# Moving sixteen row steps from the gate-matrix stage into the second selection, with a dense product every five groups

## The diff under test

The second selection takes seven row steps after a head, not five (seven of the eight heads), and seven, not five, between the last head and the first one-hot. The gate-matrix stage takes two row steps for every four groups, not three. The stage thus starts at step 167, not 151, and ends at step 199 in both. In the stage a dense product comes before every five groups, not six, so 13 of its 14 products lie between groups, not 11, and one, not three, comes after the last group. ScalarE's exponentials and Gelus for the first 128 row steps (`own_acts(0)`) move from behind the last head into the fifth, since step 152, which reads them, now comes earlier.

```diff
-AFTER_LATE = AFTER_OUT + 40
-AFTER_HOTS = AFTER_LATE + 48
+AFTER_LATE = AFTER_OUT + 7 * HEADS
+AFTER_HOTS = AFTER_LATE + 32
 def after_hot(b):
-    return AFTER_LATE + 3 * b + 3
+    return AFTER_LATE + 2 * b + 2
@@ TensorE
             for m in range(PER + 2, 2 * PER):
                 dense(m)
-                for q in range(6 * (m - PER - 2), min(6 * (m - PER - 1), TP // 4)):
+                for q in range(5 * (m - PER - 2), min(5 * (m - PER - 1), TP // 4)):
                     one_hots(q)
@@ ScalarE, for each head of the second selection
                 hidden(2 * hd)
                 hidden(2 * hd + 1)
                 pairs.step(2)
+                if hd == 4:
+                    own_acts(0)
...
-            own_acts(0)
             hidden(PER)
@@ ScalarE, gates_out(q)
-                if q % 6 == 0:
-                    hidden(PER + 2 + q // 6)
+                if q % 5 == 0:
+                    hidden(PER + 2 + q // 5)
...
-            for m in range(PER + 13, 2 * PER):
+            for m in range(PER + 15, 2 * PER):
                 hidden(m)
@@ VectorE
             for hd in range(HEADS):
                 head(hd, 1)
                 if hd < HEADS - 1:
-                    steps(AFTER_OUT + 5 * hd + 5)
+                    steps(AFTER_OUT + 7 * hd + 7)
```

## What the kernel has to compute

```python
q = (xt @ w_q).reshape(-1, 8, 2, 128)
s = einsum('nhkd,hkmd->nhkm', q, keys)
top_s, top_i = top_k(s, 16)
comb = top_s[:, :, 0, :, None] + top_s[:, :, 1, None, :]     # 256 candidates per head
best_s, best_j = top_k(comb, 16)                             # 16 of 256, expert = its pair of keys
gate = softmax(best_s)                                       # 128 experts per token, of 16384
act = gelu(einsum('nd,nkd->nk', x, u_tab[expert]))
out = einsum('nk,nkd->nd', gate * act, v_tab[expert])        # D = 2048
```

## Where the time went without the edit

| what | value |
|---|---|
| median of 3 runs | 3964.98 us (3960.78 to 3965.38) |
| profiled execution | 3963.89 us, span 3962.1 us |
| TensorE busy | 3700.1 us (93%) |
| VectorE busy | 2459.1 us (62%) |
| ScalarE busy | 411.8 us (10%) |
| mean DMA rate | 317 GB/s |
| second selection | about 1880 to 2104 us of the span |
| gate-matrix stage | about 2104 to 2327 us of the span |

### Its profile

How to read it: one execution, slowest core, us unless ns; L and a number is a source line. 1 busy time by engine, 2 the same in 40 slices (tenths; PEclk the granted TensorE clock), 3 DMA queues, 4 the chain that set the end, 5 groups by cost and what they waited for, 6 DMA issues and landing times.

```text
span 3962.1 us, 51206 instructions
## 1 busy us (share of the span) xinstructions
PE 3700.1 (93%) x21387; PEld 3127.0 (79%) x21387; DVE 2459.1 (62%) x4010; ACT 411.8 (10%) x1087; POOL 752.1 (19%) x627
## 2 busy tenths in 40 slices
PE   6899999999997999989995779999999999999998
PEld 4677777777786888877885668888888888888887
DVE  2409930012389998776888857666666666666665
ACT  1010011011000001101004730000000000000000
POOL 1000000000000222232333324322222222222220
PEclk9899999999998999999997889999999999999999
DMA  9565445465354778997887999999999999999996
GB/s 326 215 252 188 163 143 213 171 253 212 118 196 145 261 279 329 421 385 288 317 333 282 362 331 417 421 421 421 421 421 421 419 394 421 421 421 421 421 400 247
DMA packets 207213, 1256.81 MB, mean 317 GB/s; under 512 B 20183, under 2 KB 56015, under 8 KB 56694
## 3 DMA queue, kind: packets, MB, share of 16 engines
q1 hardware_dynamic: 84631, 611.24, 40.1%
q0 software_dynamic: 85360, 613.98, 38.3%
q10 hardware_dynamic: 36992, 28.31, 2.2%
HBM read 1225.96 MB, written 27.85 MB: 316 GB/s over the span
## 4 chain that ended last, share of the span: by engine, by line
PE 37%; DMA 33%; DVE 24%; issue 5%; POOL 0%; ACT 0%; DVEq 0%; SPq 0%; ACTq 0%; POOLq 0%
DMA arena<-peer_v,arena 22%; PE banks L623 21%; PE banks L924 10%; DMA arena<-peer_u,arena 8%; DVE arena L1367 4%; DVE arena L1377 3%; PE banks L646 2%; PE banks L954 1%; PE banks L605 1%; DMA arena<-w_ada 1%; DVE arena L1665 1%; DMA arena<-x_rows 1%; DVE arena L2049 1%; DVE arena L1899 1%; DVE arena L1892 1%
## 5 line engine op out<-in xcount | busy, mean ns | idle before, releaser
L924 PE MATMUL banks<-arena 128*128 128x256 f32 x8192 | 1794.6, 382 | 44.1 <-DVE arena L2073 16.2
L924 PEld LDWEIGHTS banks<-arena 128*128 128x128 f32 x8192 | 1564.8, 192 | 266.7 <-issue 44.3
L623 PE MATMUL banks<-arena 128*128 128x256 f32 (+1 forms) x6432 | 1520.7, 396 | 16.5 <-DMA arena<-w_out 5.8
L623 PEld LDWEIGHTS banks<-arena 128*128 128x128 f32 x6432 | 1218.8, 191 | 279.7 <-issue 17.8
L1377 DVE SCALAR_TENSOR_TENSOR arena<-arena 128x2048 f32<-128x2048 f32 x285 | 670.1, 2351 | 407.4 <-DMA arena<-peer_v,arena 406.9
L553 POOL DMA_INDIRECT arena<-peer_u,arena x288 | 440.9, 1531 | 1731.4 <-DVE arena L1367 1090.0
L1367 DVE SCALAR_TENSOR_TENSOR arena<-arena 128x2048 f32<-128x2048 f32 x288 | 651.7, 2289 | 111.1 <-DMA arena<-peer_u,arena 104.1
L553 POOL DMA_INDIRECT arena<-peer_v,arena x288 | 285.9, 993 | 889.0 <-DVE arena L1377 809.1
L1226 ACT ACTIVATE arena<-banks 128x256 f32<-128x256 f32 x128 | 48.8, 384 | 1461.4 <-PE banks L924 1434.9
L1019 ACT ACTIVATE arena<-banks 128x288 f32<-128x288 f32 (+1 forms) x160 | 63.7, 398 | 1000.3 <-PE banks L623 962.7
L954 PE MATMUL banks<-arena 128*128 128x128 f32 x512 | 88.6, 334 | 51.7 <-DVEq L2052 27.1
(11 more groups left out here) (276 smaller groups left out, 1654.6 us busy)
## 6 DMA issues: line engine op xcount, KB each, us to landing
arena<-peer_ut SPq DMA_DIRECT2D x128, 1024.0 KB, 9.4
arena<-peer_vd SPq DMA_DIRECT2D x128, 1024.0 KB, 9.2
arena<-w_ada SPq DMA_DIRECT2D x96, 1024.0 KB, 7.3
arena<-w_in SPq DMA_DIRECT2D x96, 1024.0 KB, 5.0
arena<-w_out SPq DMA_DIRECT2D x32, 1024.0 KB, 8.9
arena<-peer_wq SPq DMA_DIRECT2D x32, 1024.0 KB, 4.8
arena<-w_proj_b SPq DMA_DIRECT2D x16, 1024.0 KB, 6.4
arena<-w_proj_a SPq DMA_DIRECT2D x16, 1024.0 KB, 8.2
```

Source lines behind the costliest of these rows:

```text
L623: last = mm(out, w, src[:, b, :], start=k == 0, stop=k == len(blocks) - 1)
L924: last = mm(dense_out(m), slab16[j][:, k, :], rows[:, k, :], start=k == 0, stop=k == KD - 1)
```

## Timing with the edit

The edit cost 1.2% of the run time.

| | before | changed |
|---|---|---|
| median | 3962.88 us (4 runs, 3957.83 to 3965.38) | 4008.61 us (4 runs, 4005.09 to 4015.88) |
| ratio | | 1.0125, 95% interval 1.0113 to 1.0137 |
| profiled execution, span | 3963.89 us, 3962.1 us | 4005.09 us, 4003.3 us |
| first one-hot of the gate-matrix stage | 2104.1 us | 2160.7 us |
| last one-hot product of the stage | 2326.7 us | 2380.7 us |

The change made the kernel 45.7 us slower, 18 us were forecast. The last three lines of the table place the loss: the second selection ends 56.6 us later, the stage is 2.6 us shorter (220.0 us, before 222.6), and the way from its last product to the read of the gate matrix is 13.9 us shorter (7.6 us, before 21.5). The read itself takes 3.0 us more. That is 43 us, and the spans differ by 41.2.

A forecast was written before the change was run, and what follows sets the result against it. VectorE was taken to bound the second selection, cycles of dense product and groups at ScalarE's pace the gate-matrix stage. Cost 42 us, less 12 in the stage and 12 behind it: 18 us slower, 3981 us, range 3958 to 4000.

The forecast's parts named there:

- The direction: Whole kernel: slower, by 18 us; chances: slower 0.67, within 0.2% 0.19, faster 0.14.
- the path in the second selection: Second selection: VectorE sets the end, so the 16 added row steps lie on the path, 37 us.
- the added wait for rows: Second selection: with four buffers a sixth and seventh row should wait too, 5 us added.
- what the gate-matrix stage wins: Gate-matrix stage: 12.8 cycles of about 16.5 us take 211 us, against 223 us before; 12 us won.
- The 37 us for the steps themselves: Second selection: 16 added row steps of VectorE at 2.3 us each, 37 us.
- lay largely beside the product: Gate-matrix stage: reason for winning only 12 us, the dropped row steps ran largely beside TensorE's dense product.
- behind the stage: After the gate-matrix stage: one product (6.9 us) instead of three (20.7 us), about 12 us won.
- The other side: Gate-matrix stage: steps and stores hold it; it shrinks towards 162 us, kernel about 3933 us; faster 0.14.

## Afterwards

### Why the prediction was wrong

The forecast was 18 us slower, between 3958 and 4000 us; 45.7 us slower was measured, 4008.61 us. The direction was right, and so was the path in the second selection. Two terms of the sum were mis-sized, both to the kernel's favour: the added wait for rows (5 us, measured 23.6) and what the gate-matrix stage wins (12 us, measured 2.6).

**The main cause.** Sixteen row steps moved into the second selection, where VectorE sets the end, and they cost more there than their own time. The first one-hot of the gate-matrix stage came 56.6 us later. The steps themselves are 16 x 2.21 = 35 us, and the wait for gathered rows grew by 23.6 us (from 10.1 to 33.7), because a burst of seven takes three rows more than the four buffers hold. With the same seven steps split into four and three, the selection's own work between them, the wait was 1.2 us and the kernel 36 us faster, 3972.43 us; that also took away the 10 us of waits that the kernel before had. With the row steps moved and the products left as they were, the kernel took 4007.87 us against 3961.88, so this move alone is the loss.

**Mis-sized: the wait for rows.** The prediction said that a sixth and seventh row "should wait too", and put 5 us on it, 0.7 us per head, with no working behind the figure. Measured: 3.4 us per head. It had seen the fifth row's waits in the kernel before (up to 3.2 us each, 11.1 us in all); in the changed kernel the fifth rows were waited for 6.5 us, the sixth 9.5 and the seventh 18.8, together 34.9. The three rows past the buffers are asked for within 5.3 us, so they are in flight together, and the last comes latest: in a burst that began at 1987.51 us it was taken 10.3 us after GpSimd began its issue, and the seven steps took 20.4 us instead of 15.5. The 37 us for the steps themselves were nearly right.

The Trainium skill, "DMA: Bandwidth & Descriptors", section "Anatomy of one DMA — SWDGE (gpsimd) path", gives a GpSimd transfer as about 2.0 us plus its bytes over 436 GB/s; an estimate from that is 4.4 us for a 1 MB row. The trace differs: 10.3 us from issue to use, with other rows and slabs in flight, and 9.4 us with only half of each weight slab loaded. The measurement decides.

The Trainium skill, "Perfetto Trace Analysis", section "Optimization Strategy", says that one gap repeated through a stretch can mean too few buffers for the next tile. The trace agrees: of the changed kernel's 23 waits for rows in the second selection not one came before the fifth of the seven rows that follow a head. The run with two bursts, whose waits fell to 1.2 us, adds that such a gap can also be closed without a buffer, by spreading the demand.

**Mis-sized: the gate-matrix stage.** The prediction took a cycle of a product and six groups at 18.8 us, took one group off at 2.3 us, and so had 12.8 cycles of 16.5 us, a stage of 211 us, 12 us won. The first figure was right as a floor: with the row steps moved and six groups kept, cycles took 18.8 us on average and the stage 203.1 us. The step from six groups to five failed: a cycle then took 17.1 us on average, 1.7 us less and not 2.3, and the stage was 220.0 us, 2.6 us won. Put by moves, dropping 16 steps (35 us) shortened the stage by 19.5 us where the products stayed, by 20.2 us where they moved; two more products in the stage made it 17 us longer, about 8.5 us each, where the prediction's cycles imply some 10 us for both (10.7 x 18.8 = 201 us against 211). Behind the stage they had cost 6.9 us each. So with the products alone moved the kernel took 3958.62 us against 3961.88, hardly a gain.

The reason given, that the dropped steps "lay largely beside the product", doesn't hold, and the sum doesn't fit it: at 18.8 us a cycle the stage before would have lasted 201 us, and it lasted 223, so the sum itself counted some 22 us for what stood outside the cycle. In the chain of waits (the work that ended last, followed back step by step) row steps held 33.7 us of the stage before and 13.5 us of it in the changed kernel, and ScalarE's waits for late gate stores, 23.0 us, ended with them. How the 19.5 us divide between steps and stores was not tested.

**Right: behind the stage.** One product instead of three: 13.9 us won up to the read of the gate matrix, and 3.0 us given back by a slower read, 11 us in all; 12 were forecast.

**The other side.** The strongest way to a faster kernel was that the steps and the stores, and not the cycle, hold the stage, which would then shrink to about 162 us. It was partly so: with sixteen steps fewer and six groups per product the stage fell from 222.6 to 203.1 us and ScalarE's waits for the gate stores vanished. Below that the cycle of product and groups remained.

What stays open: how the 10 us of a late row divide between GpSimd, the queue of rows and the transfer on full DMA engines. With half of each weight slab loaded the waits were 31.4 us instead of 34.9 (a single run), but the DMA engines were still full while the rows were fetched; a fifth buffer wasn't tried.

### What to carry to other kernels

A buffered stream is read by its burst, not by its mean rate: with b full buffers the first b steps of a burst run without a wait, and the rows behind them are asked for only while it runs; here the three rows behind the first four cost 34.9 us of waits in all. So place the steps where the consumer's other work lies between them; here four and three instead of seven were worth 36 us. Before moving work out of a stage, look in its chain of waits for how much of that work stands on the path: a third of VectorE's 106 us of row steps did (33.7 us), and dropping 35 us of them shortened the stage by 20. And don't shorten a cycle by the pace seen in one stretch of it: groups followed each other at 2.3 us there, but a group less took only 1.7 us off the cycle.

### What the runs showed of the hardware

GpSimd's issue of the same gather took about 2.75 us for the first of several in a row, 1.9 us for most of the next ones (up to 3.1) and 0.94 us for the last, or for one alone; spans on this engine are rough. The first three issues of a burst thus take 6.6 us, as much as three row steps.

The stall of TensorE shows in its granted clock. The changed kernel, in four stretches around a wait for VectorE (columns: stretch, length, busy us of TensorE, its weight loads, VectorE, ScalarE, GpSimd; granted clock, DMA share, GB/s):

```profile
2004.00:2008.00 4.00, 0.00 (x0) 0.00 (x0) 2.32 (x3) 0.00 (x1) 0.49 (x1) 0.91 1.02 428
2008.00:2012.00 4.00, 0.70 (x3) 0.71 (x4) 3.15 (x18) 0.00 (x0) 0.94 (x1) 0.50 1.01 426
2012.00:2014.00 2.00, 2.00 (x7) 1.66 (x7) 1.64 (x10) 0.00 (x0) 0.00 (x0) 0.50 1.00 422
2014.00:2018.00 4.00, 4.00 (x20) 3.52 (x19) 3.24 (x19) 0.00 (x0) 0.00 (x0) 0.98 0.76 311
```

TensorE does nothing from 2003.5 to 2011.3 us, and its granted clock goes to 0.50 (1.2 of 2.4 GHz) and stays there for the first products after the wait. It should cost nothing here, since TensorE waits for VectorE again at the end (30.7 us); no run tested that.
